# The last expert pair of a layer: the pending scatter ahead of the up product, gate broadcasts beside the down product, outputs in halves

## What was changed

In the last pair of each layer (`last_pair`) TensorE does the pending scatter of pair 6 before it waits for the up weights. The four gate broadcasts are issued between up product, transposes, down halves and the final scatter, into banks 5 and 4 by turns, and ScalarE copies them there into four buffers instead of two. The last scatter signals each stream of its own (`summed`), and the residual of stream 0 waits for its part alone. Layer 1's x leaves in four DMAs of 256 KB, each sent after its half is added. The load of `pool_scale`, whose place in SBUF the gate buffers now share, is issued after the squares of the next norm instead of before the gates.

```diff
+        gates = work[:, 0:2048].rearrange("p (q n) -> p q n", q=4)
...
             for s, y in enumerate((y_prompt, y_sample)):
-                eng.wait_ge(x_ready, 7 + s)
-                eng.dma_start(y[0], x[:, s, :]).then_inc(y_out, 16)
-            eng.wait_ge(y_out, 32)
+                for hf in range(2):
+                    eng.wait_ge(y_half, 2 * s + hf + 1)
+                    eng.dma_start(y[0][:, 512 * hf:512 * hf + 512], x[:, s, 512 * hf:512 * hf + 512]).then_inc(y_out, 16)
+            eng.wait_ge(y_out, 64)
...
+        def gate_bank(ri):
+            return 5 - ri % 2 if ri // 4 % 2 else 4 + ri % 2
...
+            def residual_gate(ri, l, j):
+                if ri % 4 >= 2:
+                    eng.wait_ge(gate_sb, ri - 1)
+                broadcast_mod(bank[gate_bank(ri)][:, :], l, j, ri % 2, (ri % 4) // 2).then_inc(res_ready, 1)
...
                 project(bank[4], slots[0:2], of).then_inc(gate_done, 1)
+                if p == NPAIR - 1:
+                    last_pair(l, n, slots, of, wait_unit)
+                    return
...
-                if p == NPAIR - 1:
-                    eng.wait_ge(ST_ready, n + 1)
-                    eng.wait_ge(y_act, n + 1)
-                    eng.wait_ge(y_dve, n + 1)
-                    scatter(n, 0)
-                    scatter(n, 1).then_inc(scat_done, 1)
+
+            def last_pair(l, n, slots, of, wait_unit):
+                ri = 8 * l + 4
+                eng.wait_ge(y_act, n)
+                eng.wait_ge(y_dve, n)
+                eng.wait_ge(ST_ready, n)
+                scatter(n - 1, 0)
+                scatter(n - 1, 1).then_inc(scat_done, 1)
+                wait_unit(2, 3)
+                project(bank[5], slots[2:4], of).then_inc(up_done, 1)
+                eng.wait_ge(act_ready, n + 1)
+                residual_gate(ri, l, G2)
+                activation_transposes().then_inc(actT_psum, 1)
+                eng.wait_ge(actT_ready, n + 1)
+                residual_gate(ri + 1, l, G2)
+                wait_unit(4, 5)
+                down(slots[4:6], of, 0).then_inc(down_half, 1)
+                residual_gate(ri + 2, l, G2)
+                down(slots[4:6], of, 1).then_inc(down_done, 1)
+                residual_gate(ri + 3, l, G2)
+                eng.wait_ge(ST_ready, n + 1)
+                eng.wait_ge(y_act, n + 1)
+                eng.wait_ge(y_dve, n + 1)
+                scatter(n, 0).then_inc(summed, 1)
+                scatter(n, 1).then_inc(summed, 1)
...
             moe(0)
-            residual_gates(1, 0, G2)
-            eng.wait_ge(gate_sb, 7)
+            eng.wait_ge(gate_sb, 8)
             ada_products(5, range(5))
...
             moe(1)
-            residual_gates(3, 1, G2)
...
                 eng.wait_ge(actT_psum, n + 1)
                 evac(work[:, 2560:3072], bank[4]).then_inc(actT_ready, 1)
+                if p == NPAIR - 1:
+                    evac_gate(8 * l + 4)
+                    evac_gate(8 * l + 5)
                 eng.wait_ge(down_half, n + 1)
                 evac(ysb[:, 0, :], bank[6]).then_inc(y_act, 1)
+                if p == NPAIR - 1:
+                    evac_gate(8 * l + 6)
+                    evac_gate(8 * l + 7)
...
             moe(0)
-            eng.wait_ge(scat_done, NPAIR)
-            eng.dma_start(pscale, pool_scale[0:1, :].broadcast_to([P, D])).then_inc(ps_in, 16)
-            evac_gates(1)
             squares(2, 0)
             squares(2, 1)
+            eng.dma_start(pscale, pool_scale[0:1, :].broadcast_to([P, D])).then_inc(ps_in, 16)
...
             def residual(r, s):
+                if r % 2:
+                    eng.wait_ge(summed, NS * (r // 2) + s + 1)
                 for hf in range(2):
...
-                    ins = eng.tensor_tensor(tmp, bank[ri % 4][:, :], gate[:, ri % 2, :], ALU.mult)
+                    g = gates[:, ri % 4, :] if r % 2 else gate[:, ri % 2, :]
+                    ins = eng.tensor_tensor(tmp, bank[ri % 4][:, :], g, ALU.mult)
...
                     ins = eng.tensor_tensor(x[:, s, cs], x[:, s, cs], tmp, ALU.add)
-                    if hf:
+                    if r == 3:
+                        ins.then_inc(y_half, 1)
+                        eng.wait_ge(y_half, 2 * s + hf + 1)
+                    elif hf:
                         ins.then_inc(x_ready, 1)
```

More of the change, by code:

```diff
@@ L279, in trunk_kernel @@
         dve_step = sem("dve_step")
-        state_out, y_out = sem("state_out"), sem("y_out")
+        state_out, y_out, summed, y_half = sem("state_out"), sem("y_out"), sem("summed"), sem("y_half")
         block = ctx.enter_context(nc.Block())
@@ L537, in transpose_rows @@
                     last.then_inc(tr_psum, 1)
+            def residual_gate(ri, l, j):
+                if ri % 4 >= 2:
+                    eng.wait_ge(gate_sb, ri - 1)
+                broadcast_mod(bank[gate_bank(ri)][:, :], l, j, ri % 2, (ri % 4) // 2).then_inc(res_ready, 1)
             def residual_gates(r, l, j):
                 for ri in range(4 * r, 4 * r + 4):
-                    if ri % 4 >= 2:
-                        eng.wait_ge(gate_sb, ri - 1)
-                    broadcast_mod(bank[4 + ri % 2][:, :], l, j, ri % 2, (ri % 4) // 2).then_inc(res_ready, 1)
+                    residual_gate(ri, l, j)
             def zero_accumulators():
@@ L714, in pair @@
                     eng.wait_ge(y_dve, n)
-                if p + 1 < NPAIR:
-                    gathered_transposes(n + 1)
+                gathered_transposes(n + 1)
                 if p:
@@ L725, in pair @@
                 eng.wait_ge(actT_ready, n + 1)
-                eng.wait_ge(xg_act, ln + min(p + 2, NPAIR))
+                eng.wait_ge(xg_act, n + 2)
                 down(slots[4:6], of, 0).then_inc(down_half, 1)
-                eng.wait_ge(xg_dve, ln + min(p + 2, NPAIR))
+                eng.wait_ge(xg_dve, n + 2)
                 down(slots[4:6], of, 1).then_inc(down_done, 1)
-                if p == NPAIR - 1:
-                    eng.wait_ge(ST_ready, n + 1)
-                    eng.wait_ge(y_act, n + 1)
-                    eng.wait_ge(y_dve, n + 1)
-                    scatter(n, 0)
-                    scatter(n, 1).then_inc(scat_done, 1)
+            def last_pair(l, n, slots, of, wait_unit):
[22 more added lines that the diff above has]
+                scatter(n, 1).then_inc(summed, 1)
             def before(l):
@@ L924, in evac_gate @@
                 eng.wait_ge(res_ready, ri + 1)
-                if ri % 4 >= 2:
-                    eng.wait_ge(res_used, ri - 1)
-                evac(gate[:, ri % 2, :], bank[4 + ri % 2]).then_inc(gate_sb, 1)
+                if ri // 4 % 2:
+                    dst = gates[:, ri % 4, :]
+                else:
+                    dst = gate[:, ri % 2, :]
+                    if ri % 4 >= 2:
+                        eng.wait_ge(res_used, ri - 1)
+                evac(dst, bank[gate_bank(ri)]).then_inc(gate_sb, 1)
             def evac_gates(r):
@@ L1071, in _ @@
             moe(1)
-            evac_gates(3)
         @block.vector
@@ L1302, in scatter_map @@
                 if n % NPAIR >= 2:
-                    eng.wait_ge(scat_done, n - 1)
+                    eng.wait_ge(scat_done, n - 1 - n // NPAIR)
                 p = n % NPAIR
```

## The computation

```python
# in each of DEPTH = 2 layers, x has 128 x 1024 values per stream
x = x + g1 * out                                   # attention + gating (layer 0), pooling (layer 1)
h = rms_norm(x, norm2_g[l]) * (1 + sc2) + sh2
g = jnp.einsum('td,edf->tef', t, w_gate)           # t: the 256 rows of h
u = jnp.einsum('td,edf->tef', t, w_up)
a = jax.nn.silu(g) * u * gates[:, :, None]
x = x + g2 * jnp.einsum('tef,efd->td', a, w_down)  # g2: one row of 1024 per stream
```

## Baseline

| profiled execution | value |
|---|---|
| its own time | 785.47 us |
| span | 783.6 us |
| TensorE busy | 651.8 us (83%) |
| VectorE / ScalarE busy | 189.7 us (24%) / 101.1 us (13%) |
| mean granted TensorE clock | 0.911 |
| granted clock, 750 to 753 us / 753 to 762 us | 0.56 / 1.00 |
| ScalarE copy of a bank (L971, L907) | 0.60 us |
| four transposes of the activations (L631), layer 1, last pair | 0.63 us, from 759.78 us |
| two gate broadcasts (L506) back to back, at 773.65 us | 0.39 us |
| pending scatter, its two parts (L636) at 757.96 and 760.25 us | 1.98 and 1.88 us |
| output DMAs (L392), issued from 777.66 us | 2, of 512 KB |
| weights' DMA rate while they stream, 747 to 750 us | 431 GB/s |

### One profiled run, no edit

One profiled execution on the slowest core, in us unless ns is written; L12 is line 12 of the kernel. 1 busy time (PEld: TensorE's weight loads), 2 busy tenths in 40 slices (PEclk: granted clock), 3 DMA queues, 4 the chain that ended last, 5 costly groups with the idle time before them and its releaser, 6 DMA issues.

```text
span 783.6 us, 10551 instructions
## 1 busy us (share of the span) xinstructions
PE 651.8 (83%) x4444; PEld 245.0 (31%) x4447; DVE 189.7 (24%) x509; ACT 101.1 (13%) x202; POOL 18.9 (2%) x26
## 2 busy tenths in 40 slices
PE   3499999798749999889898988343999999888985
PEld 0054445333223333223233224122333332332321
DVE  0457106327630101000010027664000100100103
ACT  0110106212020000000000012211001000000001
POOL 0000000000000000000000000001000000000000
PEclk9689999999859999999999999655999999999998
DMA  8989435979999999999999999962699999999961
GB/s 341 372 317 392 187 125 195 423 305 417 432 401 426 426 426 427 427 427 425 430 427 427 424 416 421 424 283 68 244 422 427 425 424 428 427 427 427 428 258 54
DMA packets 35802, 286.00 MB, mean 365 GB/s; under 512 B 4100, under 2 KB 5892, under 8 KB 17316
## 3 DMA queue, kind: packets, MB, share of 16 engines
q1 hardware_dynamic: 32132, 272.12, 83.5%
q0 software_dynamic: 3040, 11.01, 3.7%
q10 hardware_dynamic: 576, 2.10, 0.7%
HBM read 281.55 MB, written 3.67 MB: 364 GB/s over the span
## 4 chain that ended last, share of the span: by engine, by line
PE 58%; DMA 25%; DVE 12%; issue 3%; ACT 1%; SPq 0%; DVEq 0%; ACTq 0%
PE bank L619 31%; DMA ring<-in_w_up_dram 16%; PE bank L769 9%; PE bank L636 5%; DMA ring<-in_w_gate_dram 4%; DMA ring<-in_w_ada_dram 4%; PE bank L843 3%; PE bank L491 2%; PE bank L600 2%; DVE h L1134 1%; DVE x L1152 1%; DVE work L1146 1%; PE bank L535 1%; DVE h L1120 1%; DVE hT L1266 1%
## 5 line engine op out<-in xcount | busy, mean ns | idle before, releaser
L619 PE MATMUL bank<-ring,work 128*32 128x512 f32 (+1 forms) x3072 | 352.4, 616 | 32.4 <-DMA ring<-in_w_up_dram 20.5
L619 PEld LDWEIGHTS bank<-ring,work 128*32 128x32 f32 x3072 | 100.5, 113 | 279.8 <-issue 279.8
L1317 DVE TENSOR_TENSOR work<-work,bank 128x512 f32<-128x512 f32 x16 | 11.0, 688 | 258.6 <-PE bank L619 258.6
L769 PE MATMUL bank<-ring,hT 128*128 128x512 f32 x160 | 71.0, 606 | 0.8 <-ACT hT L937 0.8
L491 PE MATMUL bank<-ring,condT 128*32 128x512 f32 x384 | 53.2, 696 | 21.3 <-DMA ring<-in_w_ada_dram 20.7
L636 PE MATMUL bank<-hT,work 128*128 128x512 f32 x128 | 60.2, 596 | 1.8 <-DVE hT L1321 1.8
L907 ACT ACTIVATE work<-bank 128x512 f32<-128x512 f32 x53 | 31.0, 597 | 234.4 <-PE bank L600 136.9
L1321 DVE COPY hT<-bank 128x512 f32<-128x512 f32 x16 | 11.1, 692 | 159.7 <-PE bank L619 159.7
L769 PEld LDWEIGHTS bank<-ring,hT 128*128 128x128 f32 x160 | 31.0, 195 | 39.7 <-issue 39.7
L971 ACT ACTIVATE work<-bank 128x512 f32<-128x512 f32 x16 | 9.6, 597 | 162.2 <-PE bank L619 162.2
L636 PEld LDWEIGHTS bank<-hT,work 128*128 128x128 f32 x128 | 22.2, 192 | 21.5 <-issue 21.5
(11 more groups left out here) (184 smaller groups left out, 358.9 us busy)
## 6 DMA issues: line engine op xcount, KB each, us to landing
ring<-in_w_gate_dram SPq DMA_DIRECT2D x32, 2048.0 KB, 29.6
ring<-in_w_up_dram SPq DMA_DIRECT2D x32, 2048.0 KB, 31.1
ring<-in_w_down_dram SPq DMA_DIRECT2D x32, 2048.0 KB, 30.3
ring<-in_w_ada_dram SPq DMA_DIRECT2D x24, 2048.0 KB, 17.2
ring<-in_w_in_dram SPq DMA_DIRECT2D x5, 2048.0 KB, 20.7
ring<-in_w_out_dram SPq DMA_DIRECT2D x2, 2048.0 KB, 9.6
h_rows<-h POOLq DMA_DIRECT2D x4, 512.0 KB, 9.8
gam<-in_norm_g_dram ACTq DMA_DIRECT2D x3, 512.0 KB, 10.2
```

What stands on the lines that cost most here:

```text
L619: last = mm(out[c0:c1, :], lhs[:, k, c0:c1], w[:, width * k + first:width * k + first + 512], start=k == 0, stop=k == nk - 1, skip_group_c ...
L769: last = mm(bank[i % 2][:, :], hT[:, k, s * P:(s + 1) * P], w[:, k, :], start=k == 0, stop=k == KD - 1)
L1317: eng.tensor_tensor(act, act, bank[5][:, :], ALU.mult).then_inc(act_ready, 1)
```

## A guess before measuring

From the last pair's up product on, TensorE and then VectorE's residual set the end. Savings of 2.2 us (layer 0), 4.7 us (layer 1) and 0.5 us (output) make 7.4 us off 790.1: 782.7 us, range 779 to 786.5.

## Measured

The edit saved 0.68% of the run time.

| | before | after |
|---|---|---|
| median of 19 runs each | 787.62 us | 782.36 us |
| ratio | 1 | 0.9932, 95% interval 0.9916 to 0.9949 |
| profiled execution, its own time | 785.47 us | 779.39 us |
| span | 783.6 us | 777.6 us |
| mean granted TensorE clock | 0.911 | 0.921 |

The ratio amounts to 5.4 us of 787.6 us, with an interval of 4.0 to 6.6 us.

The account below looks back on a forecast made before the run.

Parts of the forecast that it names:

- both layers' savings reach the end: Between the layers the chain runs through VectorE and TensorE, and layer 1's weight stream restarts on its products, so both savings count.
- The forecast of 2.8 us a layer: After the last scatter's start, the first residual starts about 1.95 us behind instead of 4.7, saving 2.8 us per layer.
- The step that failed: layer 0: Layer 0's last pair: 2.8 us saved at the end less 0.6 us lost, 2.2 us in all.
- a broadcast within it: A gate broadcast inside the down product costs 0.2 us.
- the scatter delayed the up product: Pending scatter put into the wait for up weights: up product delayed 1.7 us in layer 0, 0.8 us in layer 1.
- the gap between up and down product: Without the scatter, the 4.0 us between up and down product shrink to about 2.7 us.
- the filled wait of layer 1: Filling layer 1's wait for up weights should keep the clock, so the up product takes 7.07 instead of 8.66 us.
- an unlikely disaster of a whole product at half rate in both layers: Short products and waits halve the clock for an up product in both layers: 14 us more, 797 us; slower chance 0.05.
- Layer 1: right, a little oversized: Layer 1's last pair: 2.8 us at the residual plus 1.9 us from an earlier down product, 4.7 us saved.
- the smaller last output: At layer 1's end, the last output is half as large, saving 0.5 us.

## Afterwards

### Why the total was met, in part by luck, and one step was wrong

The forecast was 782.7 us, 7.4 us less than before; the median was 782.36 us, and by the ratio the change took 5.4 us off (0.9932, interval 0.9916 to 0.9949). The direction and the range held, but a fourth of the forecast gain didn't come. That the forecast lies within 0.4 us of the median is luck: it was counted from 790.1 us, the median of three runs of the kernel before, and 19 runs gave 787.62 us, 2.5 us less, which hides the 2.0 us of missing gain. That both layers' savings reach the end held: from layer 0's first residual to the end of layer 1's last gate product 279.7 us passed before and 279.8 us after.

**Main cause of the gain.** VectorE's first residual no longer waits for a gate that is broadcast after the last scatter, and it waits for its own stream's half of that scatter only: in the traces it starts 2.0 us behind the start of the scatter instead of 4.8 us in layer 0 and 4.7 us in layer 1. The forecast of 2.8 us a layer was right to 0.1 us (2.80 and 2.72). With the broadcasts alone moved back behind the last scatter, the distance was 4.75 us again in both layers, and layer 1's stretch from its last gate product to the end of the span was 35.7 us (32.2 with the change), 1.7 us of the 3.5 through a slower down product. So gates made early are worth 1.8 us in layer 1 by the traces, net of what the broadcasts cost beside the down product. Layer 0's stretch gives the same 1.8 us, from the two traces of early scatters whose down product there kept its clock: 25.8 us with late broadcasts, 24.0 us with early ones and the waits filled. This kernel's ratio was 0.9960; it is 2.2 us slower than the change, but the intervals overlap, so it is the traces that show this.

The early gates and the signal for each stream were not taken apart. The last scatter takes 3.67 us, so with early gates and one signal for both streams the first residual would start about 3.8 us behind its start, an estimate from that row. By it, about 1 us of the 2.7 would be the gates' and 1.8 us the signals', and with late gates the signals give nothing. No kernel had the one without the other.

**The step that failed: layer 0.** The forecast gave layer 0 2.2 us: 0.4 us later at the down product, 0.2 us for a broadcast within it, 2.8 us back at the end. The trace of the change has a layer 0 that is 0.1 us longer. The end gave back the 2.80 us. The down product started 0.74 us later in the stretch (12.85 us behind the gate product's end before, 13.59 us after; forecast 0.4): the scatter delayed the up product by 1.81 us (forecast 1.7), and the gap between up and down product shrank by 1.07 us (forecast 1.3). The large miss is behind that. From the down product's start to the last scatter's start 10.13 us passed instead of 7.98, 2.15 us more, where 0.2 had been forecast for the broadcast; 1.70 us of it is the clock, which was granted at 0.68 of 2.4 GHz in the first half of the down product, so that this half took 5.34 us against 3.64 us for the second. The last scatter of the kernel before, from which the 7.98 us and the 2.80 us count:

```profile
462.17 3.67 PE L636 MATMUL bank<-hT,work 128*128 128x512 f32 x8 [0.91 <-DVE hT L1321]
```

The forecast had looked at the clock only as a gain (the filled wait of layer 1) and as an unlikely disaster of a whole product at half rate in both layers, not as a loss of 1.7 us in one place. Moving the scatter out of the gap between up and down product, where it had kept TensorE busy, left 1.39 us of work in 2.96 us, and that gap was followed by the fall in all three traces with this order in layer 0 (the change twice, and the change in layer 0 alone). With zero products put into those waits (2.63 busy of 2.96 us) the clock stayed at 1.00, the half took 3.64 us, and the stretch was 24.0 us instead of 25.7; with the scatter put back there it stayed too. Each of these two is one trace. The timed runs don't show the loss: with the change in layer 1 alone the ratio was 0.9952, 1.6 us slower than with the change in both layers, and the intervals overlap.

The Trainium skill, page "TensorE: Matmul & The Clock Gate", section "A second HAM failure mode: psum-queue depth-cycling", describes a kernel whose TensorE idles briefly between groups of matmuls so often that its clock goes down and up. Layer 0's three traces agree in kind, with only two waits, of 0.88 and 0.69 us, ahead of a fall; layer 1's, with the same waits and no fall, don't.

**Why the holes are not the whole condition.** Layer 1 has the same order and the same waits (1.38 us of work in 2.95 us ahead of the down product), and in three traces with the change there the clock didn't fall; in a fourth, where the waits were filled, it didn't either. The kernel with the broadcasts behind the last scatter had waits of 0.88 and 0.77 us in both layers, with 0.75 us of work in 2.4 us, and the clock of its down product fell in layer 1 only. The wait of 2.7 to 2.9 us for the up weights, of layer 1 in the old order, was followed by a slow up product in two traces (8.66 and 8.77 us) and by a full-speed one in a third (7.07 us). What decides between them isn't settled.

Nor is a fall in this part of layer 0 new. With the broadcasts behind the last scatter, as in the kernel before, TensorE had short waits between them, and the product after them (the modulation for the next norm) took 6.20 us, at a granted clock of 0.68 to 0.75; with the change it took 4.50 us. Before and after:

```profile
468.39 6.20 PE L491 MATMUL bank<-ring,condT 128*32 128x512 f32 x40 [0.61 <-ACT work L907]
```

```profile
467.19 4.50 PE L497 MATMUL bank<-ring,condT 128*32 128x512 f32 x40
```

All three traces with late broadcasts in layer 0 have the 6.20 us and all five with early ones the 4.50 us. With the change it is the first transposes after that product that are slow (3.78 us at a clock of 0.50, from 479.25 us, against 2.05 us). Such a fall cost nothing that shows, as it lies behind the first residual and the 280 us from there agree before and after; the one in the down product is ahead of everything that waits.

**Layer 1: right, a little oversized.** Forecast 4.7 us and 0.5 us for the smaller last output, 5.2 in all; the traces have 4.7 us. Its terms, by the trace: the up product's end 0.73 us earlier in the stretch (0.86 later to start, 1.59 faster); 1.09 us less between up and down product, where 1.3 had been forecast (the transposes took 0.75 us instead of 0.63, the two waits 0.88 and 0.69 us, and each broadcast held TensorE for 0.31 us); 0.45 us more through the broadcast between the down halves (forecast 0.2); 2.72 us less from scatter to residual; 0.62 us less from the end of the last addition to the end of the span (3.06 to 2.44 us, forecast 0.5). The sum is 4.7 us less. The 1.59 us of faster up product came with the filled wait, but an unchanged layer 1 also showed it once, so it isn't worth 1.6 us in every execution.

On the smaller output: the Trainium skill, page "DMA: Bandwidth & Descriptors", section "Anatomy of one DMA — SWDGE (gpsimd) path", gives a DMA that GpSimd issues a fixed cost of about 2.0 us plus its bytes at 436 GB/s. An estimate by that page is 0.6 us saved for 256 KB less on the last one. The outputs here are issued by SyncE; the traces agree in the difference, with a median from issue to landing of 2.6 us for 512 KB and 2.0 us for 256 KB, and both are 0.6 us below the page's sum.

**What moving the pending scatter is worth, the times don't show.** With the scatter alone put back behind the up product the ratio was 0.9941 (0.9915 to 0.9966), within the noise of the change's 0.9932. In the traces the move lost 1.1 us in layer 0, where the fall of the clock alone cost 1.7, and gained 2.9 us in layer 1, 1.7 of them by the clock.

**Still open.** By the two stretches the traces give the whole change 4.6 us, within the measured 4.0 to 6.6 us. But with the change in layer 0 alone the kernel measured 3.9 us (2.5 to 5.3) where its trace gives 0.1 us for layer 0 and 1.5 us for a clock in layer 1 that the change doesn't touch. One profiled execution for each kernel can't say how often the clock falls in the runs that were only timed; that may be the source, and it wasn't shown. So the split between the layers (nothing gained in layer 0, all in layer 1) holds for the traces and not for the timed runs.

### What to carry to other kernels

When the last consumer needs a small operand besides the last product (a gate, a scale), make it before that product ends and signal the product by parts: here that moved the consumer from 4.7 to 2.0 us behind the last scatter. Before moving work out of a gap of TensorE into an earlier wait, write down what stays in the gap: in layer 0, 1.4 us of work in 3.0 us was followed by a product at a lower clock, which cost 1.7 us and ate most of the layer's gain in the traces, while layer 1 with the same gap kept its clock. Filler products whose result nobody reads won those 1.7 us back in the one trace taken; the timed runs don't resolve it.

### What the runs showed of the hardware that was not expected

- The same order of work, with 1.4 us of work in 3.0 us ahead of the down product, lost its clock in three of three traces in layer 0 and in none of three in layer 1; a wait of 2.7 to 2.9 us on TensorE was followed by a fall in two traces and by none in a third.
- A bf16 broadcast of 0.39 us put between two halves of a running product made the stretch from the down product's start to the last scatter's start 0.45 us longer in layer 1 (7.98 to 8.43 us), a little more than the broadcast itself takes. The broadcast behind the second half adds nothing to this, as TensorE waits there for VectorE's copy anyway.
- The end of layer 0's last gate product, ahead of all changed code, lay between 439.7 and 446.8 us in the eight traces, 7 us apart, while the 280 us between the two changed places agreed within 0.4 us in six of them and were 2.1 to 2.5 us longer in two (with the waits filled, and with the broadcasts last). A difference of whole spans of single executions says little about a change of 5 us here.
